# A two-layer decoder trunk on one core: sample setup moved into the last prompt chunk's tail, state stores by SyncE, norms on tokens as partitions

## The diff under test

The norm makes one column of sums for each block of tokens, with tokens on the partitions, takes root and reciprocal of five columns, and spreads them over 128 partitions with a second set of products into PSUM, from where VectorE's eight products read. The sample chunk's setup (staging, decays, exponentials, key products, the first lower triangle and U) moves into the last prompt chunk's tail, between its steps, with the sample tiles at places in the arena that are free by then; the SiLU of the gate tiles moves from there into the sample chunk. SyncE instead of GpSimd stores the new sample states, and VectorE scales the first two heads' states one by one.

```diff
@@ SyncE, after the loads of the states
+                for h in range(NH):
+                    sp.wait_ge(s["st_new"], l * 4 + h + 1)
+                    alone(sp)
+                    ld(O["delta_s"][ds(l, 1), :, h].rearrange("l b k v -> k (l b) v"), t["st"][:, h], "st_out")
@@ GpSimd, after the first four gathers
-                for h in range(NH):
-                    gp.wait_ge(s["st_new"], l * 4 + h + 1)
-                    st(O["delta_s"][ds(l, 1), :, h].rearrange("l b k v -> k (l b) v"), t["st"][:, h], "st_out")
@@ TensorE
             def norm(n):
                 pe.wait_ge(s["sq_added"], n * 8 + 9)
-                for h in range(2):
-                    mm = pe.matmul(half(0, h), C("ones"), gated[:, 0, h * HALF:(h + 1) * HALF], start=True, stop=True)
+                for b in range(5):
+                    w = 128 if b < 4 else NS
+                    mm = pe.matmul(ps[0:w, 0, b:b + 1], gated[:, 0, 128 * b:128 * b + w], C("ones")[:, 0:1], start=True, stop=True)
+                mm.then_inc(s["ssq_done"], 1)
+                pe.wait_ge(s["rms"], n * 2 + 2)
+                alone(pe)
+                for b in range(5):
+                    w = 128 if b < 4 else NS
+                    mm = pe.matmul(flat[:, 3072 + 128 * b:3072 + 128 * b + w], rs[0:w, b:b + 1].broadcast_to([w, 128]),
+                                   ident[0:w, 0:w], start=True, stop=True)
                 mm.then_inc(s["ssq_done"], 1)
@@
+            def sample_decays(l):
+                pe.wait_ge(s["x_gb"], l + 1)
+                for h in range(NH):
+                    hs = slice(NS * h, NS * h + NS)
+                    pe.matmul(ps[:, 2, hs], t["gB"][0:NS, h, :], C("tri4", NS), start=True, stop=True)
+                    pe.matmul(ps[:, 3, hs], t["bB"][0:NS, h, :], ident[0:NS, 0:NS], start=True, stop=True)
+                for h in range(NH):
...
+                mm.then_inc(s["x_pe"], 1)
+            def sample_keys(l):
+                pe.wait_ge(s["x_act"], l * 6 + 1)
+                turn(ps[:, 0, 0:128], flat_kc)
+                turn(ps[:, 1, 0:128], flat_vc)
+                pe.matmul(ps[:, 5, 0:128], flat_kc, flat_kc, start=True, stop=True)
+                pe.matmul(ps[:, 6, 0:128], flat_kc, flat_qc, start=True, stop=True).then_inc(s["x_pe"], 1)
@@ TensorE, chunk
                 if more:
                     decays(l, c + 1)
+                else:
+                    sample_decays(l)
                 pe.wait_ge(s["nw_sb"], it + 1)
...
                 if more:
                     turned(l, c + 1)
                     keys_by_keys(l, c + 1)
+                else:
+                    sample_keys(l)
                 pe.wait_ge(s["vn_sb"], it + 1)
@@ ScalarE
             def norm(n):
-                act.wait_ge(s["ssq_done"], n + 1)
-                act.activation(tok(gated[:, 0, :]), both(0), ACT.Sqrt, bias=eps, scale=1.0 / D).then_inc(s["rms"], 1)
+                act.wait_ge(s["ssq_done"], n * 2 + 1)
+                alone(act)
+                act.activation(rs[:, 0:4], ps[:, 0, 0:4], ACT.Sqrt, bias=eps, scale=1.0 / D)
+                act.activation(rs[0:NS, 4:5], ps[0:NS, 0, 4:5], ACT.Sqrt, bias=eps[0:NS], scale=1.0 / D).then_inc(s["rms"], 1)
@@ ScalarE, chunk
                 else:
-                    act.activation(z[:, 12:16, :], z[:, 12:16, :], ACT.Silu)
+                    sample_decays(l)
@@ ScalarE, sample_chunk
-                act.wait_ge(s["state_done"], l * 5 + 5)
...
+                act.activation(z[:, 12:16, :], z[:, 12:16, :], ACT.Silu)
                 act.wait_ge(s["x_pe"], x_step(l, "qs"))
@@ VectorE
             def norm(n, gains):
-                dve.wait_ge(s["rms"], n + 1)
-                rstd = gated[:, 0, :]
-                dve.reciprocal(rstd, rstd)
-                dve.drain()
+                dve.wait_ge(s["rms"], n * 2 + 1)
+                dve.reciprocal(rs[:, 0:4], rs[:, 0:4])
+                dve.reciprocal(rs[0:NS, 4:5], rs[0:NS, 4:5])
+                dve.drain().then_inc(s["rms"], 1)
+                rstd = flat[:, 3072:3072 + NT]
+                dve.wait_ge(s["ssq_done"], n * 2 + 2)
                 for k in range(KD):
                     stt(hT[:, k, :], xT[:, k, :], gains[:, k:k + 1], rstd, ALU.mult, ALU.mult).then_inc(s["h_done"], 1)
@@ VectorE, chunk
                 if more:
                     spread(c + 1)
                     decays(l, c + 1)
+                else:
+                    sample_decays(l)
                 dve.wait_ge(s["vn_mm"], it + 1)
                 cp(m["VN"][:, :, :], four(4)).then_inc(s["vn_sb"], 1)
                 if more:
                     lower(l, c + 1)
+                else:
+                    sample_lower(l)
```

More of the change, by code:

```diff
@@ L271, in trunk @@
         t["st"] = raw[1].rearrange("p (h b v) -> p h b v", h=4, b=8)
[L272 to L280, removed]
+        for at, n in zip(range(4 * 128, 8 * 128, 128), ("qc", "kc", "vc", "eG")):
+            t[n], _ = carve(arena, at, NH, NS)
+        for at, n in zip((*range(8 * 128, 12 * 128, 128), *range(20 * 128, 24 * 128, 128), *range(28 * 128, 32 * 128, 128)),
+                         ("DT", "LT", "LK", "QKT", "M", "U", "T", "KB", "VB", "KD", "VN", "QS")):
+            t[n], _ = carve(arena, at, 128)
+        for at, n in ((12 * 128, "gB"), (16 * 128, "bB")):
+            t[n], _ = carve(arena, at, NH, 128)
+        scol, at = carve(arena, 32 * 128, 3)
         skde, at = carve(arena, at, 1)
@@ L283, in trunk @@
         sbege, at = carve(arena, at, 1)
+        assert at <= 36 * 128
+        diag, at = carve4(arena, 36 * 128, 2, NH, 8, 36)
         assert at <= PAST + NS + 2 * 17 * 64 + RING * 1024
@@ L384, in trunk @@
         block = ctx.enter_context(nc.Block())
+        rs = gated[:, 1, 0:5]
         def alone(eng):
@@ L868, in keys_by_queries @@
                 mm.then_inc(s["kkqk"], 1)
+            def sample_decays(l):
[5 more added lines that the diff above has]
+                for h in range(NH):
+                    rows = slice(NS * h, NS * h + NS)
+                    pe.matmul(ps[rows, 3, 128:129], C("tri4", NS), t["gB"][0:NS, h, 0:1], start=True, stop=True)
+                    pe.matmul(ps[rows, 3, 129:130], C("blk4", NS), t["gB"][0:NS, h, 0:1], start=True, stop=True)
+                    mm = pe.matmul(ps[rows, 3, 130:131], ident[0:NS, 0:NS], t["bB"][0:NS, h, 0:1], start=True, stop=True)
+                mm.then_inc(s["x_pe"], 1)
+            def sample_keys(l):
+                flat_kc, flat_qc, flat_vc = (t[n].rearrange("p h n -> p (h n)") for n in ("kc", "qc", "vc"))
+                pe.wait_ge(s["x_act"], l * 6 + 1)
[3 more added lines that the diff above has]
+                pe.matmul(ps[:, 6, 0:128], flat_kc, flat_qc, start=True, stop=True).then_inc(s["x_pe"], 1)
             def chunk(l, c, more):
@@ L931, in sample_chunk @@
             def sample_chunk(l):
[L933 to L950, removed]
                 pe.wait_ge(s["x_u"], l * 2 + 1)
@@ L1425, in scaled, with sample_decays @@
                 last.then_inc(s["kv_done"], 1)
+            def sample_decays(l):
+                for i, name in enumerate(("qc", "kc", "vc")):
+                    last = copy(t[name][:, :, :], z[:, 4 * i:4 * i + 4, SEQ:NT])
+                last.then_inc(s["x_act"], 1)
+                act.wait_ge(s["x_dt"], l + 1)
+                act.activation(t["DT"], t["DT"], ACT.Exp)
+                act.activation(t["eG"][:, :, :], ps[:, 2, 0:128].rearrange("p (h n) -> p h n", h=4), ACT.Exp)
+                act.activation(secol, sgc, ACT.Exp)
+                act.activation(skde, skde, ACT.Exp).then_inc(s["x_act"], 1)
             def chunk(l, c, more):
@@ L1947, in begin, with sample_decays, sample_lower @@
                 dve.tensor_tensor(m["qc"][:, :, :], m["qc"][:, :, :], m["eG"][:, :, :], ALU.mult)
+            def sample_decays(l):
+                q = slice(0, NS)
+                cp(t["gB"][q], over(gdec[q, 4, :], 128))
+                cp(t["bB"][q], over(beta[q, 4, :], 128)).then_inc(s["x_gb"], 1)
+                dve.wait_ge(s["x_pe"], x_step(l, "decay"))
+                cp(scol, ps[:, 3, 128:131])
+                dve.drain()
+                stt(t["DT"], ps[:, 2, 0:128], sgc, C("neg4"), ALU.subtract, ALU.add)
+                dve.tensor_tensor(skde, sblk, sgc, ALU.subtract).then_inc(s["x_dt"], 1)
+            def sample_lower(l):
+                dve.wait_ge(s["x_act"], l * 6 + 2)
+                dve.tensor_tensor(sbege, sbeta, secol, ALU.mult).then_inc(s["x_bege"], 1)
+                dve.wait_ge(s["x_pe"], x_step(l, "kkqk"))
+                dve.tensor_tensor(t["LT"], t["DT"], ps[:, 5, 0:128], ALU.mult)
+                dve.drain()
+                dve.tensor_tensor(t["LT"], t["LT"], ps[:, 3, 0:128], ALU.mult)
+                dve.tensor_tensor(t["QKT"], t["DT"], ps[:, 6, 0:128], ALU.mult)
+                dve.drain()
+                dve.tensor_tensor(t["LK"], t["LT"], C("lm")[:, 0:128], ALU.mult)
+                dve.drain()
```

(7 more changed lines are left out.)

## The program it belongs to

```python
xp = xp + half_ffn(xp, norm_ffn1[l], w1_gate[l], w1_up[l], w1_down[l])   # the same for xs
mix_p = mixing_prompt(rms_norm(xp, norm_mix[l]), lp)     # delta rule, window attention, differential attention
mix_s = mixing_sample(rms_norm(xs, norm_mix[l]), lp, state_conv[l], state_delta[l], ...)
xp = xp + mix_p @ w_out[l]                                # the same for xs
xp = xp + half_ffn(xp, norm_ffn2[l], ...)                 # after the last layer: rms_norm(xp, final_norm)

def step(s, inp):                                         # gated delta rule, one chunk
    q_i, k_i, u_i, w_i, g_i, qk_i = inp                   # u, w: solutions with the triangular matrix I + L
    v_new = u_i - w_i @ s
    o = (q_i * exp(g_i)) @ s + qk_i @ v_new
    s = s * exp(g_last) + (k_i * exp(g_last - g_i)).T @ v_new
    return s, o
```

## Where the time went without the edit

| | |
|---|---|
| median of three runs | 3238.71 us (3229.45 to 3239.58) |
| the profiled execution, its span | 3233.26 us, 3231.6 us |
| TensorE busy, granted clock | 2968.1 us (92%), 0.953 |
| VectorE, ScalarE, GpSimd busy | 1523.6, 660.1, 180.8 us |
| chain that ended last | PE 86%, DVE 5%, ACT 3%, issue 2%, DMA 2% |

### One profiled run, no edit

How to read it: one execution, slowest core, us unless ns; L and a number is a source line. 1 busy time by engine, 2 the same in 40 slices (tenths; PEclk the granted TensorE clock), 3 DMA queues, 4 the chain that set the end, 5 groups by cost and what they waited for, 6 DMA issues and landing times.

```text
span 3231.6 us, 45975 instructions
## 1 busy us (share of the span) xinstructions
PE 2968.1 (92%) x16542; PEld 2416.4 (75%) x16542; DVE 1523.6 (47%) x2818; ACT 660.1 (20%) x1257; POOL 180.8 (6%) x215
## 2 busy tenths in 40 slices
PE   6999999998888889999979999999887979899996
PEld 4888878887765568888768888788786657688885
DVE  5444545336554544445354453453465544544534
ACT  1111001223364211110011100122334541111000
POOL 3000000000032000000000000000002320000000
PEclk8999999999898999999989999999898989999998
DMA  8422222220068723222232222222103685222221
GB/s 164 121 78 78 62 82 65 65 73 10 30 200 232 208 78 90 79 78 59 65 102 78 78 62 77 70 75 68 56 0 122 215 236 149 66 78 78 62 77 59
DMA packets 358996, 301.12 MB, mean 93 GB/s; under 512 B 14738, under 2 KB 330348, under 8 KB 358674
## 3 DMA queue, kind: packets, MB, share of 16 engines
q1 hardware_dynamic: 333436, 213.78, 23.7%
q0 software_dynamic: 25408, 85.31, 8.9%
HBM read 287.21 MB, written 14.45 MB: 93 GB/s over the span
## 4 chain that ended last, share of the span: by engine, by line
PE 86%; DVE 5%; ACT 3%; issue 2%; DMA 2%; DVEq 1%; SPq 0%; ACTq 0%; POOL 0%; POOLq 0%
PE banks L687 30%; PE banks L743 17%; PE banks L799 13%; PE banks L710 5%; PE banks L1227 4%; PE banks L654 4%; PE banks L892 2%; PE banks L896 2%; PE banks L884 1%; PE banks L1058 1%; ACT arena L1293 1%; PE banks L1122 1%; DVE normed_or_mixed L1655 1%; ACT weight_slots L1509 1%; PE banks L819 1%
## 5 line engine op out<-in xcount | busy, mean ns | idle before, releaser
L799 PE MATMUL banks<-normed_or_mixed,weight_slots 128*128 128x272 f32 x1792 | 418.5, 396 | 10.5 <-DVE normed_or_mixed L1655 10.5
L799 PEld LDWEIGHTS banks<-normed_or_mixed,weight_slots 128*128 128x128 f32 x1792 | 343.7, 192 | 83.7 <-DVE normed_or_mixed L1655 12.0
L687 PE MATMUL banks<-arena 128*128 128x272 f32 x1408 | 345.6, 400 | 14.8 <-DVE arena L1680 14.8
L687 PE MATMUL banks<-normed_or_mixed,arena 128*128 128x272 f32 x1408 | 337.0, 392 | 0.0
L687 PEld LDWEIGHTS banks<-arena 128*128 128x128 f32 x1408 | 272.6, 194 | 75.2 <-DVE arena L1680 17.7
L687 PEld LDWEIGHTS banks<-normed_or_mixed,arena 128*128 128x128 f32 x1408 | 267.5, 190 | 55.1
L1293 ACT ACTIVATE hidden_or_projected<-banks 128x1024 f32<-128x1024 f32 (+4 forms) x160 | 137.4, 865 | 227.3 <-PE banks L654 148.2
L743 PE MATMUL banks<-hidden_or_projected,keys_values_by_token 128*128 128x272 f32 x704 | 177.0, 392 | 0.0
L743 PE MATMUL banks<-hidden_or_projected,weight_slots 128*128 128x272 f32 x704 | 169.2, 392 | 0.0
L743 PE MATMUL banks<-arena,keys_values_by_token 128*128 128x272 f32 x704 | 169.2, 392 | 0.0
L654 PE MATMUL banks<-constants,hidden_or_projected 128*128 128x128 f32 (+2 forms) x880 | 130.6, 299 | 32.1 <-DMA hidden_or_projected<-in_x_sample 11.7
(11 more groups left out here) (374 smaller groups left out, 4364.4 us busy)
## 6 DMA issues: line engine op xcount, KB each, us to landing
weight_slots<-in_w_down SPq DMA_DIRECT2D x128, 256.0 KB
weight_slots<-in_w_in SPq DMA_DIRECT2D x28, 1024.0 KB
keys_values_by_token<-in_w_gate SPq DMA_DIRECT2D x48, 512.0 KB, 5.0
keys_values_by_token<-in_w_up SPq DMA_DIRECT2D x48, 512.0 KB, 5.2
weight_slots<-in_w_gate SPq DMA_DIRECT2D x40, 512.0 KB, 5.0
weight_slots<-in_w_up SPq DMA_DIRECT2D x40, 512.0 KB, 5.0
hidden_or_projected<-in_cache_win_k SPq DMA_DIRECT2D x112, 128.0 KB, 4.1
weight_slots<-in_w_down SPq DMA_DIRECT2D x64, 192.0 KB
```

The lines of the kernel that those rows point to most:

```text
L687: mm = pe.matmul(ps[:, bank, 0:HALF], weights[:, k, :], acts[:, k, :], start=first and k == 0, stop=k == 3, skip_group_check=True)
L799: mm = pe.matmul(half(bank + 2 * u, h), wslot[:, slot, at:at + 128], hT[:, k, h * HALF:(h + 1) * HALF], start=k == 0, stop=k == KD - 1)
```

## Measured

Change in run time: -0.4%.

The changed kernel takes 3220.12 us (median of 5, 3210.4 to 3228.82); the kernel before, beside it, 3238.14 us (median of 5, 3226.81 to 3239.58). The ratio is 0.996, 95% interval 0.9941 to 0.9979: faster by about 13 us, 7 to 19 us, where 26.7 us were forecast. The medians differ by 18 us; equal programs scatter by over 10 us from run to run, so the pieces are read from the traces.

The account below looks back on a forecast made before the run. The prediction saw no engine at its peak around the change, only a chain of small handoffs whose length counts. Norms, sample setup and state stores gave 3238.7 - 12.6 - 11 - 3 = 3212 us, range 3195 to 3226.

Parts of the forecast that it names:

- seven norms: All norms with tokens as partitions: about 1.8 us net saved in each, 7 x 1.8 = 12.6 us.
- the sample setup: Setup moved into the last prompt chunk's tail: 5.5 us off the chain in each layer, 11 us.
- the stores: State stores leaving GpSimd's queue let the fifth key gather start some 5 us earlier: 1.5 us in each layer, 3 us.
- the saving of 1.8 us in each norm: Net gain of one norm, priced on the last norm's chain of about 6.5 us, after TensorE's second trip.
- the sums 1.4 us: In each norm, TensorE's ten passes of one column, each with a full weight load, at a low clock: 1.4 us.
- root and reciprocal 0.8 us: In each norm, root and reciprocal shrink to five columns: about 0.8 us for both with their handoffs.
- spreading 2.1 us: In each norm, TensorE's ten passes to spread the roots over 128 partitions: 2.1 us.
- 0.5 us for reading PSUM: In each norm, VectorE's eight products read PSUM, perhaps 0.06 us more each.
- The small decay products: In the sample setup, TensorE's 4.0 us stay on the chain, now ahead of the prompt's new values.
- The forecast's case for a slower kernel: Small products cost 7 us in each layer, norms gain nothing, stores delay gathers: about 3246 us; slower given 0.03.
- The up to 1 us charged for GpSimd's memset meeting the T copy: In the moved sample setup, GpSimd's memset meets the T copy: up to 1 us off the 6.3 us saved.
- The fifth gather: At the fifth key gather, TensorE waited only 1.19 us, since ScalarE's copies hold it before that.

## Afterwards

### Why the prediction missed its size

The forecast was 3212 us, by 12.6 us from seven norms, 11 us from the sample setup and 3 us from the stores. The direction held and the time of 3220.12 us is within the stated 3195 to 3226 us, but the gain by the ratio of 0.996 is 13 us, half of the 26.7 us forecast. The main cause: the norms gave 1.0 us instead of 12.6 us, so the step that failed is the saving of 1.8 us in each norm. The setup and the stores, forecast at 14 us together, gave 12.0 us up to the start of attention in the two layers. With the norms of before put back the changed kernel took 3216.82 us, ratio 0.9937 to the kernel before, and the new norms alone had the ratio 0.9986.

**The norm's own terms.** Forecast was a saving of 1.8 us in each: the sums 1.4 us, root and reciprocal 0.8 us, spreading 2.1 us, and 0.5 us for reading PSUM, against 6.5 us. These terms leave 1.7 us, or 12 us in all; the slip is small. In the final norm the trace shows 2.04 us for the sums, though they have one column each, 2.62 us for the spreading and 1.28 us for the table load; the PSUM source cost nothing (773 ns instead of 779 ns a product). The stretch grew from 6.61 to 6.90 us. The spreading took 2.61 us in all seven norms, at a granted clock of 0.50, the lower of TensorE's two levels (1.2 GHz). The sums took 1.21 us in two norms at a granted 1.00 (2.4 GHz) and 2.03 to 2.06 us in the other five at 0.50 to 0.52.

**The table load, left out of the sum.** Before, the root carried the wait itself, and its table load ran ahead of the wait. Now a semaphore instruction of its own stands between wait and root, and the load comes behind both. ScalarE's timeline in the final norm, before:

```profile
3195.80 1.28 ACT L1308 ACT_TABLE_LOAD   x1
3198.81 0.71 ACT L1308 ACTIVATE hidden_or_projected<-banks,constants 128x544 f32<-128x544 f32 x1 [1.73 <-PE banks L681]
```

and after:

```profile
3184.29 1.28 ACT L1329 ACT_TABLE_LOAD   x1 [2.94 <-PE banks L686]
3185.59 0.26 ACT L1329 ACTIVATE hidden_or_projected<-banks,constants 128x4 f32<-128x4 f32 x1
```

That the extra instruction moved the load is read from the order of instructions; no run took that instruction out alone. With one root on a constant ahead of the wait, the second, fifth and seventh norm were 2.0, 1.6 and 1.3 us shorter; 1.3 us in each are the load, the rest is the clock of the sums, which was higher in that run. The Trainium skill, "ScalarE: Activation LUTs", section "What ACT_TABLE_LOAD costs", puts the load at about 1283 ns and a drain of about 1380 ns on top; the trace agrees with the load (1283 ns in all five) and shows no such drain: in the final norm the load starts 0.09 us after the sums' end, and the root 0.02 us after the load's.

**Every norm was priced like the last.** In the first, third, fourth and sixth norm VectorE still has weights to mix when the root is done, and reaches the reciprocal later. VectorE's timeline in the third norm, before:

```profile
1172.51 0.69 DVE L1671 TENSOR_TENSOR arena<-keys_values_by_token,arena 128x512 f32<-128x512 f32 x1
1173.12 3.55 DVE L1652 RECIPROCAL hidden_or_projected<-hidden_or_projected 128x544 f32<-128x544 f32 x1
1176.74 1.48 DVE L1655 SCALAR_TENSOR_TENSOR normed_or_mixed<-residual,layer_norm,hidden_or_projected 128x544 f32<-128x544 f32 x2
```

and after:

```profile
1159.17 0.69 DVE L1696 TENSOR_TENSOR arena<-keys_values_by_token,arena 128x512 f32<-128x512 f32 x1
1159.78 0.17 DVE L1674 RECIPROCAL hidden_or_projected<-hidden_or_projected 128x4 f32<-128x4 f32 x1
1159.87 0.12 DVE L1675 RECIPROCAL hidden_or_projected<-hidden_or_projected 32x1 f32<-32x1 f32 x1
1160.17 2.61 PE L692 MATMUL banks<-constants,hidden_or_projected 128*128 128x128 f32 x10 [2.17 <-DVEq L1676]
1162.81 2.86 DVE L1680 SCALAR_TENSOR_TENSOR normed_or_mixed<-residual,layer_norm,banks 128x544 f32<-128x544 f32 x4 [2.82 <-PE banks L692]
```

The root, done at 1172.06 before and at 1158.5 after, waits for VectorE both times. So sums and root are off the path and what they save gains nothing: 1176.74 - 1173.12 = 3.62 us became 1162.81 - 1159.78 = 3.03 us, 0.6 us of gain.

**The sample setup held, and was priced low.** 5.5 us were forecast for each layer; the T copy came 8.7 and 8.8 us sooner, and 10.44 us after the last level in every kernel with the move. The small decay products took 2.4 us at a granted clock of 1.00 between the prompt's products instead of 4.0 us at 0.56, and only 1.6 us of them delayed the prompt's new values. The forecast's case for a slower kernel had counted 7 us of TensorE for them in each layer; that did not come, and its 3246 us had not been added up from its terms.

Of the 8.7 us, 6 us are left at the start of attention. The earlier sample chunk uncovered a wait that the forecast had put at nothing: VectorE now waits 2.77 us in the first and 2.76 us in the second layer until the prompt's state is stored, where it waited for no store before, and in the second layer this stands on the chain that ended last. In the first layer it is 9.2 instead of 7.4 us from the T copy to VectorE's next copy out of PSUM, 10.7 instead of 11.7 us from there through the states, and 8.6 instead of 6.8 us from the last state to the first bias:

```profile
871.83 0.91 DVE L2065 MEMSET arena<- 128x1024 f32 x1 [2.77 <-DMA out_delta_p<-arena]
...
894.98 0.29 DVE L2204 TENSOR_TENSOR sample_bias_c_new<-sample_bias_c,constants 128x32 f32<-128x32 f32 x2 [2.35 <-DMA out_delta_s<-weight_slots]
```

The second row is attention's first bias, which waits for the stores of the sample states; before, that wait was 0.57 us in this layer.

The up to 1 us charged for GpSimd's memset meeting the T copy did not come: that copy ran from 866.48 us for 0.28 us, against 0.30 us before, and the memset began at 866.72, when the copy was nearly over. Whether the two would collide is not shown by it. Before, the memset lay on a copy of VectorE from SBUF:

```profile
865.12 2.12 POOL L600 MEMSET arena<- 128x2304 f32 x1 [138.23 <-DVE arena L1978]
865.21 2.31 DVE L1987 COPY arena<-small 32x512 f32<-32x512 f32 x1
```

After, that copy comes before the memset and takes 0.41 us. The Trainium skill, "SBUF — State Buffer", section "SBUF: two separate sides", calls the port pair that GpSimd shares with a VectorE instruction in a two-port mode an exclusive lock, held for the whole instruction; the trace before agrees, for this copy ended 0.3 us after the memset.

**The stores.** 3 us were forecast. The fifth gather no longer holds TensorE, as foreseen (1.19 and 2.33 us in the two layers before, 0 after; the forecast had read the first alone), but the time from the last state to attention's first bias, which waits for the stores, grew from 6.8 and 6.5 us to 8.6 us. With the stores back on GpSimd the kernel took 3221.44 us, ratio 0.9953, close to the changed kernel's 0.996: what the queue is worth, up to the few microseconds forecast, stays open.

### What to carry to other kernels

Shrinking one long operation by a second trip through another engine has to pay for that trip at the clock which is granted there, for its handoffs and for what they uncover: here a reciprocal of 3.55 us gave way to products of 2.62 us at a granted 0.50, plus a table load. Keep a table load ahead of the wait by a dummy activation on a constant; here that was worth 1.3 us in each of three norms, more than the 1.0 us of the new layout in all seven. Price each occurrence of a step by its own neighbours: in four of seven norms VectorE came late, and sums and root were off the path. Work that moves forward can meet a store that has not landed: here 2.77 us.

### What the runs showed that was not expected

Ten passes with one column each took 2.04 to 2.06 us at the lower clock and 1.21 us at the higher, about as long as the four passes of 272 columns that they replaced (2.18 and 1.18 us): a pass of one column cost some 0.2 us at the lower clock and one of 272 columns 0.55 us, far from the ratio of their columns. And the FFN stretches kept their time to 1.6 us (435.4 to 437.0 us in all six traces), while from layer to layer and run to run the mixing blocks of like kernels moved by over 10 us (687.7 and 683.0 us before, 685.0 and 696.7 us with the norms alone), so a change of 1 us per norm can only be read from the stretch itself.
